# Expert weights of w1 and w3 read as runs of 8 KB, with strided columns in the transposes of tokens

## The chip, the cores and the metric

The kernel runs on one core of one Trainium2 chip. The metric is the device time of one launch in microseconds. Before the change it is 2671.28 us, the median of 3 runs (2666.35 to 2671.68).

## The reference, cut to what matters

One layer of a hybrid decoder on 512 tokens of width 2048, float32: a mixer (stick-breaking attention beside a gated delta rule), then a mixture of 32 experts of which each token uses two. The change concerns the experts only:

```python
def expert_block(args):
    xb, e = args                                   # xb: a block of up to 128 tokens x 2048
    hid = jax.nn.silu(xb @ w1[e]) * (xb @ w3[e])   # w1, w3: 32 x 2048 x 512
    return hid @ w2[e]                             # w2: 32 x 512 x 2048
```

The sum over the 2048 input features (or over the 512 hidden features for w2) can be taken in any order, as long as weights and activations agree on which feature stands on which of the 128 partitions in which step.

## The kernel before

The kernel is a row of stages: setup, input projection, attention, delta rule, output projection, routing, experts. The routing stage makes a list of items, one for each expert and, where an expert has over 128 tokens, one more for each further block. Here 32 items run, from about 1430 us to the end.

An item is 12 chunks of weights. A chunk is 1 MB, 128 partitions x 4 rows x 512 columns: four chunks of w1 (gate), four of w3 (up), four of w2 (down, each 512 of the 2048 output columns). In the steady loop the order of chunks is four of w3, two of w1 of the next item, the four of w2, and the last two of w1 of the next item (`PLACES`, L1489). Each chunk passes through four engines. SP's DMA queue loads it into one of the six slots of `e_raw` (`load`, L1508 to L1511) as soon as DVE has released the slot. ScalarE (ACT) rounds it into `e_hi` (L1580), VectorE (DVE) writes the remainder to `e_lo` (L1637), which also releases the slot, and TensorE (PE) runs 12 matmuls on it: four row groups times three products, hi x hi, hi x lo and lo x hi (L1727 to L1729). `e_hi` and `e_lo` have three slots each.

The weights are the moving operand of these matmuls. The stationary operand is the item's tokens (`e_xh`, `e_xl`) or its hidden tile (`e_hh`, `e_hl`), 128 columns at a time, with the features on the partitions. They get there by transposes on PE: GpSimd gathers the item's tokens by indirect DMA into `e_xg` (128 tokens x 2048), PE turns 16 squares of it (`transpose_x`, L1716 to L1723) in four groups of four, and ACT and DVE split the result. The hidden tile `e_hid` (128 x 512) is turned the same way in four squares (L1776). In a transpose the data is the stationary operand, that is what a weight load (LDWEIGHTS) reads, and the identity is the moving one. The result of an item is scattered with addition into the output by GpSimd (L1562).

Which feature lies on which partition is set by three views (L1833 to L1835), `(k p) n`: partition p of step k holds row 128k + p of the weight matrix. A chunk of w1 or w3 is then 512 neighbouring rows, and each of its 128 x 4 pieces is one row of 2 KB. The transposes match: square f takes columns 128f to 128f + 127 of the tokens. The first four chunks of w1 are loaded in the routing stage (L1248), ahead of the expert stage.

Of the kernel before, what the change touches and what calls it, by code (L numbers as in the profile page):

```python
# [28 lines left out]
P = 128  # L29
# [3 lines left out]
KT = D // P  # L33
# [9 lines left out]
KC = 4  # L43
# [4 lines left out]
FE = 512  # L48
# [1137 lines left out]
def route_stage(nc, s, io, x2, tab_pos, tab_val, items, e_raw, e_raw_in):  # L1186

    NL = NG + NE
    with ExitStack() as ctx:
# [47 lines left out]
        ps = s.ps  # L1237

        @block.sync
        def _(sp):  # L1240
            sp.dma_start(wr[:, :, 0:NG], io.w_group.rearrange("(k p) n -> p k n", p=P)).then_inc(w_in, 16)
            sp.dma_start(wr[:, :, NG:NL], io.w_expert.rearrange("(k p) n -> p k n", p=P)).then_inc(w_in, 16)
            sp.dma_start(bias[:, 0:NG], io.b_group.broadcast_to([P, NG])).then_inc(w_in, 16)
            sp.dma_start(bias[:, NG:NL], io.b_expert.broadcast_to([P, NE])).then_inc(w_in, 16)
            sp.dma_start(w2row[:], io.norm2_row.broadcast_to([P, D])).then_inc(norm_in, 16)

            for ch in range(4):
                sp.dma_start(e_raw[:, ch], io.w1_v[:, 0, ch * KC:(ch + 1) * KC, :]).then_inc(e_raw_in[ch], 16)  # L1248
            for t in range(NT):
                sp.wait_ge(xnd, t + 1)  # L1250
                sp.dma_start(io.xn[t * P:(t + 1) * P, :], xn[:, t, :]).then_inc(stored, 16)

            sp.dma_start(io.out.rearrange("(t p) d -> p t d", p=P), x2[:]).then_inc(stored, 16)
            sp.wait_ge(stored, NT * 16 + 16)
# [187 lines left out]
def expert_stage(nc, s, io, tab_pos, tab_val, items, raw, raw_in, spare):  # L1442
# [7 lines left out]
    with ExitStack() as ctx:  # L1450
# [12 lines left out]
        xg = [sb(f"e_xg{u}", [P, D]) for u in range(2)]  # L1463
# [3 lines left out]
        hid = sb("e_hid", [P, FE])  # L1467
# [15 lines left out]
        ps = s.ps  # L1483
        G, U, XB, HB, YB, TB = 0, 1, 2, 4, 5, 7
# [20 lines left out]

        @block.sync
        def _(sp):
            def load(k, q, src):  # L1508
                n = slot_of(q, E_RAW)
                sp.wait_ge(lo_done[n], before(k, q, E_RAW) + AHEAD)  # L1510
                sp.dma_start(raw[:, n], src.rearrange("p e k n -> p (e k) n")).then_inc(raw_in[n], 16)  # L1511

            def pair(i, final):
                for u in range(2):
                    k = i * 2 + u
                    up, gate_next, down = PLACES[final and u == 1]
                    e = item(sp, 1, k, NE - 1)
                    e_next = item(sp, 1, k + 1, NE - 1) if gate_next else None
                    for q in range(len(up) + len(gate_next) + len(down)):
                        if q in up:  # L1520
                            c = up.index(q)
                            load(k, q, io.w3_v[:, bass.ds(e, 1), c * KC:(c + 1) * KC, :])
                        elif q in gate_next:
                            c = gate_next.index(q)
                            load(k, q, io.w1_v[:, bass.ds(e_next, 1), c * KC:(c + 1) * KC, :])
                        else:
                            c = down.index(q)
                            load(k, q, io.w2_v[:, bass.ds(e, 1), :, c * FE:(c + 1) * FE])

            full = full_pairs(sp)  # L1530
            with sp.Fori(0, full) as i:
                pair(i, False)
            pair(full, True)
# [171 lines left out]
        @block.tensor  # L1705
        def _(pe):
            def table(k, code, first):
                pe.wait_ge(sel_done, k + 1)
                if not first:
                    pe.wait_ge(slot_done, k)  # L1710
                for t in range(NT):
                    mm = nc.tensor.matmul(ps[:, TB, 0:2], sel[:, t, :], tab_val[:, bass.ds(code, 1), t, :].rearrange(  # L1712
                        "p c v -> p (c v)"), start=t == 0, stop=t == NT - 1)
                mm.then_inc(tab_mm, 1)

            def transpose_x(k, u, r, n_rows, fresh=False):  # L1716
                if r == 0:
                    pe.wait_ge(rows_in[u], n_rows)
                if not fresh:
                    pe.wait_ge(xlo_done, k * XR + (r - 1))  # L1720
                for j in range(4):
                    f = 4 * r + j
                    tp = nc.tensor.transpose(ps[:, XB + r % 2, j * P:(j + 1) * P], xg[u][:, f * P:(f + 1) * P], s.ident[:])  # L1723
                tp.then_inc(xt_mm, 1)

            def three(out, a_hi, a_lo, b_hi, b_lo, first, last):
                nc.tensor.matmul(out, a_hi, b_hi, start=first, stop=False)  # L1727
                nc.tensor.matmul(out, a_lo, b_hi, start=False, stop=False)  # L1728
                return nc.tensor.matmul(out, a_hi, b_lo, start=False, stop=last)  # L1729

            def chunk(k, q, bank, a_hi, a_lo, c, n_chunks):

                n, m = slot_of(q, E_RAW), slot_of(q, SPLIT)
                pe.wait_ge(lo_done[n], before(k, q, E_RAW) + 1 + AHEAD)
                for j in range(KC):
                    f = c * KC + j
                    mm = three(ps[:, bank, :], a_hi[:, f, :], a_lo[:, f, :], hi[:, m, j], lo[:, m, j],
                               f == 0, f == n_chunks * KC - 1)
                mm.then_inc(mm_done[m], 1)

            for u in range(2):
                table(u, item(pe, 0, u, PAD_CODE), u == 0)
            for r in range(XR):
                transpose_x(0, 0, r, 16, fresh=r < 2)
            pe.wait_ge(xlo_done, XR)
            for c in range(PRE):
                chunk(0, c - PRE, G, xT_hi[0], xT_lo[0], c, PRE)
                if c:
                    transpose_x(1, 1, c - 1, 16)
            transpose_x(1, 1, XR - 1, 16)  # L1750

            def pair(i, final):
                for u in range(2):
                    k = i * 2 + u
                    n_rows = i * 16 + 32
                    up, gate_next, down = PLACES[final and u == 1]
                    for q in range(len(up) + len(gate_next) + len(down)):
                        if q in up:
                            chunk(k, q, U, xT_hi[u], xT_lo[u], up.index(q), 4)
                        elif q in gate_next:  # L1760
                            if q == gate_next[0]:
                                pe.wait_ge(silu_done, k + 1)
                                pe.wait_ge(xlo_done, k * XR + 2 * XR)
                            chunk(k, q, G, xT_hi[1 - u], xT_lo[1 - u], gate_next.index(q), 4)
                        else:
                            c = down.index(q)
                            if c == 0:
                                pe.wait_ge(hl_done, k + 1)
                            if c >= 2:
                                pe.wait_ge(y_done, k * 4 + (c - 1))  # L1770
                            chunk(k, q, YB + c % 2, hT_hi, hT_lo, 0, 1)

                        if q == (gate_next or up[3:])[0]:
                            pe.wait_ge(hid_done, k + 1)
                            for j in range(KC):
                                tp = nc.tensor.transpose(ps[:, HB, j * P:(j + 1) * P], hid[:, j * P:(j + 1) * P], s.ident[:])  # L1776
                            tp.then_inc(ht_mm, 1)
                        elif not final and q == up[1]:
                            table(k + 2, item(pe, 0, k + 2, PAD_CODE), False)
                        elif not final and q == gate_next[1]:  # L1780
                            transpose_x(k + 2, u, 0, n_rows)
                            transpose_x(k + 2, u, 1, n_rows)
                        elif not final and q in down[:2]:
                            transpose_x(k + 2, u, 2 + down.index(q), n_rows)

            full = full_pairs(pe)
            with pe.Fori(0, full) as i:
                pair(i, False)
            pair(full, True)


# [29 lines left out]
def views(io, a):  # L1821
# [8 lines left out]
    io.w_o_v = a["w_o"].rearrange("l (k p) n -> p (l k) n", p=P)  # L1830
    io.w_group, io.w_expert = a["w_group"][0], a["w_expert"][0]
    io.b_group, io.b_expert = a["b_group"], a["b_expert"]
    io.w1_v = a["w1"][0].rearrange("e (k p) n -> p e k n", p=P)  # L1833
    io.w3_v = a["w3"][0].rearrange("e (k p) n -> p e k n", p=P)
    io.w2_v = a["w2"][0].rearrange("e (k p) n -> p e k n", p=P)  # L1835
    io.proj_qkv = io.proj[0:TILE_GQ].rearrange("(g e) p t -> p g e t", g=3)
    io.proj_gdn = io.proj[TILE_GQ:TILE_GZ].rearrange("(g e) p t -> p g e t", g=3)
    io.proj_z = io.proj[TILE_GZ:].rearrange("e p t -> p e t")
# [30 lines left out]
```

## Time and profile before

| | |
|---|---|
| Median of 3 runs | 2671.28 us |
| Span of the profiled execution | 2670.6 us |
| PE busy | 2396.4 us (90%) |
| Weight loads (PEld) busy | 1960.1 us (73%) |
| DVE busy | 1524.1 us (57%) |
| ACT busy | 1312.6 us (49%) |
| Loads of e_raw | 384 of 1 MB, 12.1 us from issue to landing |

The profile is of one execution. PE is the matmul side of TensorE, PEld its weight loads, which run beside matmuls. The granted clock (PEclk) is given in tenths in the slices and as a number in the stretches. Shares are averages over stages with different limits, so what a change in one stage is worth is read from that stage. The profile's line numbers are those of the code shown here.

### The profile page before, as it was taken

How to read it: one execution, taken by the hardware profiler on the slowest of the kernel's cores; microseconds unless marked ns; L12 is line 12 of the kernel's file. 1: busy time of each engine (PE TensorE's matmuls, PEld its weight loads, DVE VectorE, ACT ScalarE, POOL GpSimd, SP SyncE). 2: the span in 40 equal slices, each digit the busy share in tenths (PEclk: the TensorE clock that was granted, in tenths of full speed). 3: DMA queues.
4: the chain of work that ended last, by engine and by line, in shares of the span. 5: the costliest groups of instructions: out<-in, count | busy, mean ns of one | idle time of the engine just before them, and what ended most of it. 6: DMA issues, size and time to landing. Idle time of an engine off the chain costs nothing. (4 is left out here: it accounts for less than half of the span.)

```text
span 2670.6 us, 31559 instructions
## 1 busy us (share of the span) xinstructions
PE 2396.4 (90%) x11386; PEld 1960.1 (73%) x11387; DVE 1524.1 (57%) x1526; ACT 1312.6 (49%) x1241; POOL 254.5 (10%) x198
## 2 busy tenths in 40 slices
PE   6999999998875887779974999999999999999996
PEld 5888888886543777667864788877887777777885
DVE  4222222221447557522225888888888888888885
ACT  4212221211643433321132777777777777777775
POOL 0000000000004124300001011000110011000100
PEclk9999999999986888889986999999999999999999
DMA  5343333331111000042153999999999999999995
GB/s 190 116 137 114 123 126 110 126 110 51 52 55 48 24 24 0 1 173 79 63 206 104 318 361 359 353 342 340 357 345 342 353 346 354 349 343 357 357 355 191
DMA packets 270671, 544.29 MB, mean 204 GB/s; under 512 B 21955, under 2 KB 22054, under 8 KB 266278
## 3 DMA queue, kind: packets, MB, share of 16 engines
q1 hardware_dynamic: 257078, 508.05, 54.7%
q0 software_dynamic: 13552, 35.69, 4.2%
q8 instruction: 26, 0.43, 0.1%
q14 instruction: 15, 0.12, 0.0%
HBM read 537.37 MB, written 56.62 MB: 222 GB/s over the span
## 5 line engine op out<-in xcount | busy, mean ns | idle before, releaser
L1637 DVE TENSOR_TENSOR e_lo<-e_raw,e_hi 128x2048 fp32r<-128x2048 f32 x384 | 874.5, 2287 | 76.4 <-ACT e_hi L1580 75.5
L1580 ACT CAST e_hi<-e_raw 128x2048 fp32r<-128x2048 f32 x384 | 734.3, 1913 | 188.8 <-DMA e_raw<-in_w 127.3
L1727 PE MATMUL ps<-e_hi,e_xh 128*128 128x512 f32 x1024 | 409.5, 400 | 27.0 <-DVE e_lo L1637 25.6
L1729 PE MATMUL ps<-e_lo,e_xh 128*128 128x512 f32 x1024 | 401.8, 392 | 0.0
L1728 PE MATMUL ps<-e_hi,e_xl 128*128 128x512 f32 x1024 | 400.5, 391 | 0.0
L322 DVE TENSOR_TENSOR w_lo<-w_raw,w_hi 128x2048 fp32r<-128x2048 f32 x56 | 128.3, 2292 | 470.5 <-ACT w_hi L287 470.5
L345 PE MATMUL ps<-hT_hi,w_hi 128*128 128x512 f32 x896 | 349.5, 390 | 6.5 <-DVE w_lo L322 6.5
L346 PE MATMUL ps<-hT_lo,w_hi 128*128 128x512 f32 x896 | 349.1, 390 | 0.0
L347 PE MATMUL ps<-hT_hi,w_lo 128*128 128x512 f32 x896 | 349.0, 390 | 0.0
L287 ACT ACTIVATE w_hi<-w_raw 128x2048 fp32r<-128x2048 f32 x56 | 107.2, 1916 | 467.3 <-PE ps L347 465.5
L1727 PEld LDWEIGHTS ps<-e_hi,e_xh 128*128 128x128 f32 x1024 | 193.3, 189 | 76.3 <-issue 24.2
L1729 PEld LDWEIGHTS ps<-e_lo,e_xh 128*128 128x128 f32 x1024 | 193.0, 188 | 42.7
L1728 PEld LDWEIGHTS ps<-e_hi,e_xl 128*128 128x128 f32 x1024 | 193.7, 189 | 37.5
L1727 PE MATMUL ps<-e_hi,e_hh 128*128 128x512 f32 x512 | 208.1, 407 | 9.2 <-DVE e_lo L1637 6.7
L1729 PE MATMUL ps<-e_lo,e_hh 128*128 128x512 f32 x512 | 200.6, 392 | 0.0
L1728 PE MATMUL ps<-e_hi,e_hl 128*128 128x512 f32 x512 | 199.6, 390 | 0.0
L345 PEld LDWEIGHTS ps<-hT_hi,w_hi 128*128 128x128 f32 x896 | 168.6, 188 | 41.6 <-DVE w_lo L322 6.6
L347 PEld LDWEIGHTS ps<-hT_hi,w_lo 128*128 128x128 f32 x896 | 168.5, 188 | 35.1
L346 PEld LDWEIGHTS ps<-hT_lo,w_hi 128*128 128x128 f32 x896 | 168.6, 188 | 35.0
L1562 POOL DMA_INDIRECT out<-x,e_row_i x32 | 62.3, 1946 | 768.6 <-ACT x L1591 768.6
L1179 PE MATMUL ps<-o_hi,mix_hi 128*128 128x512 f32 x256 | 102.1, 399 | 22.1 <-DVE o_lo L1156 22.1
L1727 PEld LDWEIGHTS ps<-e_hi,e_hh 128*128 128x128 f32 x512 | 96.2, 188 | 32.4 <-issue 13.0
(297 smaller groups left out, 3004.2 us busy)
## 6 DMA issues: line engine op xcount, KB each, us to landing
e_raw<-in_w SPq DMA_DIRECT2D x384, 1024.0 KB, 12.1
w_raw<-in_w_in SPq DMA_DIRECT2D x56, 1024.0 KB, 5.2
o_raw<-in_w_o SPq DMA_DIRECT2D x16, 1024.0 KB, 5.2
proj_scratch<-p_stage POOLq DMA_DIRECT2D x14, 1024.0 KB, 8.8
s_qkv<-proj_scratch SPq DMA_DIRECT2D x8, 768.0 KB, 4.9
d_raw<-proj_scratch SPq DMA_DIRECT2D x8, 768.0 KB, 4.6
xs<-in_x SPq DMA_DIRECT2D x4, 1024.0 KB, 10.0
x<-in_x POOLq DMA_DIRECT2D x1, 4096.0 KB, 16.5
```

The lines of the kernel that those rows point to most:

```text
L287: nc.scalar.activation(hi[:, ch % 2], raw[:, ch % RAW], ACT.Copy).then_inc(hi_done, 1)
L322: nc.vector.tensor_tensor(lo[:, ch % 2], raw[:, ch % RAW], hi[:, ch % 2].bitcast(F32), ALU.subtract).then_inc(lo_done, 1)
L345: nc.tensor.matmul(out, hi[:, ch % 2, k, w], hT_hi[:, kt, :], start=kt == 0, stop=False)
L346: nc.tensor.matmul(out, hi[:, ch % 2, k, w], hT_lo[:, kt, :], start=False, stop=False)
L347: mm = nc.tensor.matmul(out, lo[:, ch % 2, k, w], hT_hi[:, kt, :], start=False, stop=kt == KT - 1)
L1179: nc.tensor.matmul(out, mix_hi[:, kt, tok], hi[:, ch % 2, k], start=kt == 0, stop=False)
L1562: pool.indirect_dma_start(out=io.out, out_offset=bass.IndirectOffsetOnAxis(ap=row_i[u][:, 0:1], axis=0), in_=y[u][:], in_offset=None, boun ...
L1580: nc.scalar.copy(hi[:, m], raw[:, n]).then_inc(hi_done, 1)
L1637: nc.vector.tensor_tensor(lo[:, m], raw[:, n], hi[:, m].bitcast(F32), ALU.subtract).then_inc(lo_done[n], 1)
L1727: nc.tensor.matmul(out, a_hi, b_hi, start=first, stop=False)
L1728: nc.tensor.matmul(out, a_lo, b_hi, start=False, stop=False)
L1729: return nc.tensor.matmul(out, a_hi, b_lo, start=False, stop=last)
```

## The change

The three views of the expert weights become `(p k) n`: partition p holds neighbouring rows, 16 of w1 and w3 (16p to 16p + 15) and 4 of w2. A chunk of w1 or w3 takes four of a partition's 16 rows, which lie together in memory, and is loaded with both sides flattened, so that each partition reads one run of 8 KB; the runs of neighbouring partitions lie 32 KB apart. A chunk of w2 is still 128 x 4 pieces of 2 KB, of other rows than before. To match, square f of the tokens takes the columns f, f + 16, f + 32 and so on (a step of 64 bytes), and square j of the hidden tile the columns j, j + 4, j + 8 and so on (a step of 16 bytes). The number of instructions, the order of each engine, the slots and the waits stay as they were.

```diff
 # routing stage, SP
             for ch in range(4):
-                sp.dma_start(e_raw[:, ch], io.w1_v[:, 0, ch * KC:(ch + 1) * KC, :]).then_inc(e_raw_in[ch], 16)
+                sp.dma_start(e_raw[:, ch].rearrange("p k n -> p (k n)"), io.w1_v[:, 0, ch * KC:(ch + 1) * KC, :].rearrange("p k n -> p (k n)")).then_inc(e_raw_in[ch], 16)
...
 # expert stage, SP
+            def flat(tile):
+                return tile.rearrange("p k n -> p (k n)")
+
+            def wide(tile):
+                return tile
+
+            def rows(view, e, c):
+                return view[:, bass.ds(e, 1), c * KC:(c + 1) * KC, :].rearrange("p e k n -> p (e k n)")
+
+            def load(k, q, src, shape):
                 n = slot_of(q, E_RAW)
                 sp.wait_ge(lo_done[n], before(k, q, E_RAW) + AHEAD)
-                sp.dma_start(raw[:, n], src.rearrange("p e k n -> p (e k) n")).then_inc(raw_in[n], 16)
+                sp.dma_start(shape(raw[:, n]), src).then_inc(raw_in[n], 16)
...
-                            load(k, q, io.w3_v[:, bass.ds(e, 1), c * KC:(c + 1) * KC, :])
+                            load(k, q, rows(io.w3_v, e, c), flat)
...
-                            load(k, q, io.w1_v[:, bass.ds(e_next, 1), c * KC:(c + 1) * KC, :])
+                            load(k, q, rows(io.w1_v, e_next, c), flat)
...
-                            load(k, q, io.w2_v[:, bass.ds(e, 1), :, c * FE:(c + 1) * FE])
+                            load(k, q, io.w2_v[:, bass.ds(e, 1), :, c * FE:(c + 1) * FE].rearrange("p e k n -> p (e k) n"), wide)
...
 # expert stage, PE, transpose_x
-                    tp = nc.tensor.transpose(ps[:, XB + r % 2, j * P:(j + 1) * P], xg[u][:, f * P:(f + 1) * P], s.ident[:])
+                    tp = nc.tensor.transpose(ps[:, XB + r % 2, j * P:(j + 1) * P], xg[u][:, bass.ds(f, P, step=KT)], s.ident[:])
...
 # expert stage, PE, hidden tile
-                                tp = nc.tensor.transpose(ps[:, HB, j * P:(j + 1) * P], hid[:, j * P:(j + 1) * P], s.ident[:])
+                                tp = nc.tensor.transpose(ps[:, HB, j * P:(j + 1) * P], hid[:, bass.ds(j, P, step=KC)], s.ident[:])
...
 # views
-    io.w1_v = a["w1"][0].rearrange("e (k p) n -> p e k n", p=P)
-    io.w3_v = a["w3"][0].rearrange("e (k p) n -> p e k n", p=P)
-    io.w2_v = a["w2"][0].rearrange("e (k p) n -> p e k n", p=P)
+    io.w1_v = a["w1"][0].rearrange("e (p k) n -> p e k n", p=P)
+    io.w3_v = a["w3"][0].rearrange("e (p k) n -> p e k n", p=P)
+    io.w2_v = a["w2"][0].rearrange("e (p k) n -> p e k n", p=P)
```

## Rows read from the trace of the kernel before

**Rows 1.** The page's 40 slices of the span: PE, DMA share, GB/s moved.

```profile
PE   6999999998875887779974999999999999999996
...
DMA  5343333331111000042153999999999999999995
GB/s 190 116 137 114 123 126 110 126 110 51 52 55 48 24 24 0 1 173 79 63 206 104 318 361 359 353 342 340 357 345 342 353 346 354 349 343 357 357 355 191
```

**Rows 2.** Stretches of the expert stage; columns as in the first line.

```profile
core 0: us, PE busy (x) PEld busy (x) DVE busy (x) ACT busy (x) POOL busy (x), PEclk, DMA share, GB/s
1800.00:1840.00 40.00, 36.58 (x175) 29.84 (x174) 31.84 (x27) 28.14 (x23) 2.99 (x2) 1.00 0.98 333
2525.37:2561.63 36.26, 36.26 (x176) 29.86 (x174) 31.72 (x26) 28.30 (x22) 4.04 (x2) 1.00 1.03 365
1480.00:2645.00 1165.00, 1133.11 (x5335) 926.68 (x5334) 986.31 (x795) 876.74 (x682) 109.61 (x61) 1.00 1.00 348
```

**Rows 3.** Source view of L1615: count, ns min/median/max, first and last start.

```profile
L1615 ACT ACTIVATE e_act<-ps x32: 590/598/601, 1470.5 to 2628.6; 128x512 f32<-128x512 f32 x32
```

**Rows 4.** Waits of 1480:2645: who waited for whom, total us, times, longest.

```profile
ACT e_hi L1580 <- DMA e_raw<-in_w: 127.3, 77, 4.7
...
DVE e_lo L1637 <- ACT e_hi L1580: 72.0, 120, 2.9
...
PE ps L1727 <- DVE e_lo L1637: 25.4, 21, 1.9
```

**Rows 5.** The chain that ended last, 1800:1850: start us, us, what.

```profile
1803.99 17.42 DMA e_raw<-in_w
```

**Rows 6.** DMA view of 1480:2645: packets; queues with MB, share; issues, us to landing.

```profile
DMA packets 204951, 405.86 MB, mean 348 GB/s; under 512 B 12766, under 2 KB 12766, under 8 KB 202972
...
q1 hardware_dynamic: 196158, 389.57, 94.5%
q0 software_dynamic: 8784, 16.18, 5.4%
...
e_raw<-in_w SPq DMA_DIRECT2D x371, 1024.0 KB, 12.1
```

**Rows 7.** DMA view of 3:13 (x loads), then 20:26 (w_in loads).

```profile
DMA packets 583, 4.25 MB, mean 425 GB/s; under 512 B 64, under 2 KB 64, under 8 KB 64
...
DMA packets 1165, 2.32 MB, mean 387 GB/s; under 512 B 32, under 2 KB 32, under 8 KB 1165
```

**Rows 8.** The page's DMA issues: KB each, median us to landing.

```profile
w_raw<-in_w_in SPq DMA_DIRECT2D x56, 1024.0 KB, 5.2
o_raw<-in_w_o SPq DMA_DIRECT2D x16, 1024.0 KB, 5.2
```

**Rows 9.** Timeline of transposes and weight loads (start us, us), and their groups.

```profile
1530.86 0.60 PE L1723 MATMUL ps<-ident,e_xg 128*128 128x128 f32 x4
...
1523.72 0.60 PE L1776 MATMUL ps<-ident,e_hid 128*128 128x128 f32 x4
...
1523.49 0.58 PEld L1776 LDWEIGHTS ps<-ident,e_hid 128*128 128x128 f32 x4
...
L1723 PE MATMUL ps<-ident,e_xg 128*128 128x128 f32 x480 | 67.4, 273 | 3.2 <-DVE e_xl L1652 2.0 <-DMA e_xg<-xn_scratch,e_next_i 1.0
...
L1723 PEld LDWEIGHTS ps<-ident,e_xg 128*128 128x128 f32 x480 | 56.7, 140 | 17.4 <-DVE e_xl L1652 6.3 <-issue 1.4
```

**Rows 10.** Groups of the routing stage on DVE: count, busy us, mean ns.

```profile
L1383 DVE TENSOR_SCALAR tab_pos<-posm 128x128 f32<-128x128 f32 x4 | 0.8, 261 | 0.0
...
L1648 DVE TENSOR_SCALAR e_next_i<-ps 128x1 uint32<-128x1 f32 x3 | 0.4, 148 | 0.0
L1373 DVE TENSOR_TENSOR tab_val<-gm 128x128 f32<-128x128 f32 x1 | 0.4, 386 | 0.0
...
L1368 DVE TENSOR_TENSOR M<-M 128x128 f32<-128x128 f32 x1 | 0.3, 291 | 0.0
```

**Rows 11.** The group of L1641 in 1480:2645, contiguous reads of 128 values.

```profile
L1641 DVE TENSOR_SCALAR e_sel<-slot,tab_pos 128x128 f32<-128x128 f32 x116 | 25.2, 279 | 0.0
```

More of the change, by code:

```diff
@@ L1507, in _ @@
         def _(sp):
-            def load(k, q, src):
+            def flat(tile):
[5 more added lines that the diff above has]
+            def load(k, q, src, shape):
                 n = slot_of(q, E_RAW)
                 sp.wait_ge(lo_done[n], before(k, q, E_RAW) + AHEAD)
-                sp.dma_start(raw[:, n], src.rearrange("p e k n -> p (e k) n")).then_inc(raw_in[n], 16)
+                sp.dma_start(shape(raw[:, n]), src).then_inc(raw_in[n], 16)
             def pair(i, final):
```

## The prediction

> **What bounds the kernel now.** I read the page's slices first. From the 24th slice to the last but one two digits stand at the top together: PE at 9 and the DMA share at 9, with 340 to 361 GB/s moved [rows 1]. Everything the change touches lies there, in the expert stage, about 1165 us of 2670.6. So the question is which of the two comes last. The table by stretch answers it. From 1480 to 2645 us the PE is busy 1133.11 of 1165.00 us at granted clock 1.00 (the 2.4 GHz level), with the DMA share at 1.00: PE lacks 31.9 us, DMA lacks nothing [rows 2]. One item where PE never waits takes 36.26 us; the stretch 1800 to 1840 shows the other case, PE 36.58 of 40.00 us, where the DMA engines are just as busy but deliver 333 instead of 365 GB/s [rows 2]. The activation that occurs once per item runs 32 times, first at 1470.5 and last at 2628.6 us: 1158.1/31 = 37.36 us an item [rows 3]. So an item costs 1.1 us more than PE alone needs.
>
> The waits name the supplier. PE waits 25.4 us for the DVE subtraction of a weight chunk, but that is only the last link: ACT waits 127.3 us (77 times) for the DMA of e_raw, and DVE waits for ACT [rows 4]. The chain that ended last shows the sequence in one starved item: 17.42 us of DMA stand in it in one piece, from one issue to the landing [rows 5]. Loads land 12.1 us after issue in the median, though one alone would need about 3 us: they queue behind each other, which is bandwidth and not latency [rows 6]. DVE (986 us busy of 1165) and ACT (877 us) are far from their ends [rows 2].
>
> **What the change does, part by part.**
>
> *Loads of w1 and w3 (8 of the 12 loads of an item).* A load of 1 MB goes from 512 runs of 2 KB to 128 runs of 8 KB; bytes, count and slots stay. The rows hold a comparison of the two sizes: at the start of the kernel the stretch of x loads, nearly all 8 KB runs (583 packets, 4.25 MB), moved 425 GB/s, and the stretch of w_in loads, all 2 KB, moved 387, both with the engines full [rows 7]. That is 9% less time per byte (387/425 = 0.911). The loads of e_raw are 389 of 406 MB in the stage [rows 6], two thirds of them w1 and w3, so 0.64 of all bytes gain: the DMA time of an item becomes 37.36 x (1 - 0.64 x 0.089) = 35.2 us, below PE's 36.26. PE becomes the bound if the gain on these loads is over (1 - 36.26/37.36)/0.64 = 4.6%; half of what the rows show suffices. Most of the 31.9 us then goes. Not all: the rate is uneven. PE needs 348 x 37.36/36.26 = 359 GB/s; the worst stretch had 333, which becomes 353. I leave 4 us for such stretches: **-28 us**. Bounds: 0 (no gain) and -31.9 (every wait gone). I take a value near the full gain because the threshold is half the measured difference.
>
> *Spread of the addresses.* Before, one load of w1 is one contiguous megabyte; after, partitions read 32 KB apart. Pitch alone has no visible price here: loads of w_in (rows 28.1 KB apart) and of w_o (rows 8 KB apart) both land in 5.2 us [rows 8]. I take 0. Against: the gathers and scatters, which move rows of 8 KB one by one, take 5.4% of the engines' time for 16.18 MB, 62 ns per KB, where the 2 KB loads take 94.5% for 389.57 MB, 45 ns per KB [rows 6]; these also hold small packets and accumulation, so they are a poor comparison, but they are the only 8 KB transfers in this stage. Worst end: the w1 and w3 loads don't get faster.
>
> *Loads of w2.* Still 2 KB runs, the same bytes in another order: 0 by the same rows. The four first loads of w1 in the routing stage are issued some 60 us ahead of their use: nothing waits for them, 0.
>
> *Transposes with strided columns.* 512 transposes of gathered tokens (a column every 64 bytes) and 128 of the hidden tile (every 16 bytes), 20 an item. The data is the stationary operand, so what changes is the weight load. Its time is not hidden: four transposes take 0.60 us, so with 0.273 us for one they start 109 ns apart, less than the 140 ns of one weight load, which overlap in part [rows 9]; the load of 128 columns, 0.85 ns each, sets the pace, not the matmul. The first load of a group is hidden: it starts at 1523.49, its transpose at 1523.72, so it may grow by 90 ns for free. That leaves 3 of 4, or 480 transposes, on PE's path: **each 10 ns per load costs 4.8 us of the span**. No strided weight load stands in the trace before. The nearest rows are those of the DVE with 128 values per partition [rows 10]. Low end: L1383 reads with a step of 128 bytes and takes 261 ns, the contiguous L1641 279 ns [rows 11]: no penalty. High end: L1373 writes with a step of 32 bytes and takes 386 ns against 291 for L1368, the same sum written contiguously: +95 ns. I go by L1383, because it reads, as the weight load does, and its rate, (261 - 148)/128 = 0.88 ns a value with the 148 ns of the one-value L1648 taken off, is nearly the pace the weight load needs: 0.03 ns x 128 = 4 ns, x 480 = **+2 us**. A gain is excluded: nothing of the step is taken away. The end above is 480 x 95 ns = +46 us.
>
> A rule speaks against this. The Trainium skill, Advanced Engine Details and Errata, section Memory Cachelines, says that SBUF has lines of 16 bytes, that at least two hits on a line are needed to absorb the latency, and that a different line at each access costs a penalty. Both new steps touch a new line with every column, so by the rule the weight loads slow down. L1383 does so too and shows nothing, L1373 shows 95 ns; so the trace agrees in one place and not in the other, and the rule stands below as the first rival.
>
> *Order and waits.* No wait and no instruction is added or moved, PE's program order and SP's queue are the same.
>
> **Sum.** 2670.6 - 28 + 2 = 2644.6 us of span. The median of the runs, 2671.28, is 0.7 above this execution: **2645 us**.
>
> **The rivals.**
>
> 1. *The strided weight load becomes the new bound (slower).* Place: L1723 and L1776. Price: +95 ns a load as at L1373 gives +46 us of PE time. The item then costs PE 36.26 + 46/32 = 37.7 us, more than DMA takes now, so all 31.9 us of DMA wait are covered whether or not the loads get faster: 2671 + 46 - 32 = 2685. If a column took twice its time, +109 ns: 480 x 0.109 = 52, and 19 ns for each of the 160 first loads of a group, 3 more: 2671 + 55 - 32 = 2694. It decides from 31.9/480 = 66 ns a load. For it: L1373, and that the load is exposed. Against it: L1383. Chance 0.27; time 2690. This is what the skill's rule on lines would do here.
>
> 2. *A partial penalty*, about half of 95 ns: +23 - 32 = 2662. Chance 0.11.
>
> 3. *The loads do not get faster* (the 62 ns per KB of the indirect transfers, or the rate is set by memory and not by runs): the 31.9 us stay, 2671 to 2673. Chance 0.08. For it: the 333 GB/s with full engines at 1800 us, a slowness that no run length explains. Against it: 425 against 387.
>
> 4. *The spread addresses slow the loads.* With DMA already at share 1.00 each per cent on 0.64 of the bytes costs 7.5 us: over 2680. Chance 0.04.
>
> **How the numbers follow.** The forecast has 0.50, with its own range 2636 to 2656. About 0.2% is what a measurement of this kernel can tell from no change, that is 2666 to 2677. Faster: 0.50 and most of rival 2, 0.59. Same: rival 3 and the rest, 0.11. Slower: rival 1 and the most of rival 4, 0.30. The range must reach into rival 1, else it holds only 0.6: 2636 to 2696.
>
> **What would show it.** Step one: in the stage DMA share below 1.00, ACT's 127.3 us for e_raw under 30, landing well under 12.1 us. Step two: PE idle in the stage under 6 us, items 36.3 us apart throughout. Step three: L1723's and L1776's weight loads at 140 ns, transposes 109 ns apart. If that step reads 200 ns or more, rival 1 has it. If landing stays near 12 us with PE idle near 32, it is rival 3. The forecast is wrong if either the step between transposes grows by over 20 ns or the 8 KB loads gain under 4.6%.

## The result: 0.5% slower, and the profile after

| | before | after |
|---|---|---|
| Median | 2669.62 us (4 runs, 2666.35 to 2671.68) | 2681.07 us (4 runs, 2679.55 to 2686.11) |
| Ratio, 95% interval | | 1.0047 (1.0032 to 1.0061) |
| Span of the profiled execution | 2670.6 us | 2679.8 us |

2645 us and faster was forecast. The time lies inside the range of 2636 to 2696, but on the other side of no change. The kernel before has one run more here than ahead of the prediction, so its median has moved from 2671.28 to 2669.62. The lines of the code have moved: L1580, L1637, L1723, L1727 and L1776 of before are L1589, L1646, L1732, L1736 and L1785 now.

Who waited for whom in the expert stage of the kernel after, 1480 to 2655 us; [rows 4] are the same lines before:

```profile
PE ps L1732 <- DMA e_xg<-xn_scratch,e_next_i: 30.0, 14, 3.9
...
PE ps L1736 <- DVE e_lo L1646: 0.9, 1, 0.9
...
ACT e_hi L1589 <- PE ps L1738: 126.3, 156, 1.7
```

The supply of weights is cured: PE's wait for e_lo falls from 25.4 to 0.9 us, and ACT no longer waits for e_raw (127.3 us before) but for PE. In its place stands a wait that took 1.0 us in the trace before: PE waits 30.0 us, 14 times, for the gather of the tokens.

The stretches of after (columns as in [rows 2]), then the DMA view of 1480 to 2645 beside [rows 6]:

```profile
1480.00:2655.00 1175.00, 1141.28 (x5333) 945.25 (x5332) 990.75 (x796) 876.74 (x681) 126.60 (x61) 0.99 0.97 345
1745.00:1755.00 10.00, 7.13 (x30) 5.66 (x29) 7.51 (x6) 4.26 (x4) 0.00 (x0) 0.83 1.00 379
```

```profile
DMA packets 110176, 405.24 MB, mean 348 GB/s; under 512 B 12748, under 2 KB 12748, under 8 KB 76710
...
q1 hardware_dynamic: 101384, 388.97, 92.0%
q0 software_dynamic: 8784, 16.18, 5.7%
...
e_raw<-in_w SPq DMA_DIRECT2D x371, 1024.0 KB, 8.4
...
e_xg<-xn_scratch,e_next_i POOLq DMA_INDIRECT x30, 9.5
```

The same gather line in 1480 to 2645 us of the kernel before:

```profile
e_xg<-xn_scratch,e_next_i POOLq DMA_INDIRECT x30, 8.0
```

PE lacks 1175.00 - 1141.28 = 33.7 us. That stretch is 10 us longer than that of before; over the same 31 items, shown further down, PE is idle for 31.6 us now and was for 29.6: not less. The loads land in 8.4 us and not 12.1, the gathers in 9.5 and not 8.0. The queue of the weight loads spends 92.0% for 388.97 MB, before 94.5% for 389.57: 2.5% less engine time per byte. And the granted clock, 1.00 throughout before, is 0.99, with 0.83 in the ten microseconds around the end of one of the long waits.

The chain of work that ended last around that wait (start us, us, what):

```profile
1724.96 13.12 DMA out<-x,e_row_i
1738.58 0.73 issue
1739.31 10.11 DMA e_xg<-xn_scratch,e_next_i
1749.53 1.49 PE ps L1732 x8
1751.02 0.43 PE ps L1736
1751.45 0.43 PE ps L1737
```

This is the new bound, and it starts an item earlier: the scatter of the last item lands after 13.12 us, only then does GpSimd issue the next gather, which lands after 10.11 us, and PE needs the tokens right behind the second w1 chunk of the item. The eight transposes then take 1.49 us, and matmuls follow 0.43 us apart where 0.23 is usual: the clock had fallen to its lower level (1.2 GHz) in the wait. In general the scatters are not slower than before: they land after 10.7 us in the median and after 10.5 before.

### The profile page after: what moved, and what is told of

Same layout as the page of the kernel before. It is cut to its first block and busy times, and to the rows that moved or that the text cites. A ratio compares the mean times of both kernels' runs of the same rounds, so it can differ in the third digit from the quotient of the medians.

```text
span 2679.8 us, 31559 instructions
## 1 busy us (share of the span) xinstructions
PE 2403.8 (90%) x11386; PEld 1978.7 (74%) x11387; DVE 1527.5 (57%) x1526; ACT 1313.0 (49%) x1241; POOL 271.8 (10%) x198
## 2 busy tenths in 40 slices
DMA packets 172367, 544.29 MB, mean 203 GB/s; under 512 B 21955, under 2 KB 22054, under 8 KB 135206
## 5 line engine op out<-in xcount | busy, mean ns | idle before, releaser
L1646 DVE TENSOR_TENSOR e_lo<-e_raw,e_hi 128x2048 fp32r<-128x2048 f32 x384 | 873.1, 2288 | 68.2 <-ACT e_hi L1589 67.1
L1589 ACT CAST e_hi<-e_raw 128x2048 fp32r<-128x2048 f32 x384 | 734.8, 1914 | 130.4 <-PE ps L1738 130.0
L1736 PE MATMUL ps<-e_hi,e_xh 128*128 128x512 f32 x1024 | 408.8, 399 | 8.3 <-DVE e_lo L1646 6.9
L1736 PEld LDWEIGHTS ps<-e_hi,e_xh 128*128 128x128 f32 x1024 | 193.3, 189 | 51.6 <-DVE e_lo L1646 12.0
L1736 PE MATMUL ps<-e_hi,e_hh 128*128 128x512 f32 x512 | 211.7, 414 | 2.9 <-DVE e_hl L1702 2.1
L1179 PE MATMUL ps<-o_hi,mix_hi 128*128 128x512 f32 x256 | 102.1, 399 | 22.3 <-DVE o_lo L1156 22.3
L1736 PEld LDWEIGHTS ps<-e_hi,e_hh 128*128 128x128 f32 x512 | 98.8, 193 | 23.3 <-DVE e_hl L1702 2.2
```

What stands on the lines that cost most here:

```text
L1179: nc.tensor.matmul(out, mix_hi[:, kt, tok], hi[:, ch % 2, k], start=kt == 0, stop=False)
L1589: nc.scalar.copy(hi[:, m], raw[:, n]).then_inc(hi_done, 1)
L1646: nc.vector.tensor_tensor(lo[:, m], raw[:, n], hi[:, m].bitcast(F32), ALU.subtract).then_inc(lo_done[n], 1)
```

## Experiments

Ratios are to the kernel before, run beside each on the same chip, with 95% intervals. The numbers of waits, clocks and landings are of one profiled execution of each.

### What of the change costs: the turned columns or the loads (plain_turns)

```diff
-xg[u][:, bass.ds(f, P, step=KT)]          # L1732
+xg[u][:, f * P:(f + 1) * P]
-hid[:, bass.ds(j, P, step=KC)]            # L1785
+hid[:, j * P:(j + 1) * P]
```

> The changed kernel with the transposes reading contiguous columns again (L1732 and L1785), loads as changed. Left out on purpose: tokens and hidden features no longer stand on the partitions of their weights, so the sums are of other pairs; the amount of work is the same. Theory S (the strided weight loads are what costs the 10 us): the time falls to 2640 to 2650 us, PE's wait for the gather goes too. Theory Q (indirect transfers take turns with bigger packets and arrive late; the stride costs PE only some 4 us): the wait for e_xg at L1732 stays at 25 to 35 us and the time is 2674 to 2679.

Measured: 2674.53 us, ratio 1.0000 (0.9990 to 1.0009).

```profile
PE ps L1732 <- DMA e_xg<-xn_scratch,e_next_i: 27.3, 12, 4.1
```

The weight loads of the same run's token transposes:

```profile
L1732 PEld LDWEIGHTS ps<-ident,e_xg 128*128 128x128 f32 x480 | 58.8, 144 | 43.8 <-issue 32.3 <-DVE e_xl L1661 2.5
```

The wait for the gather is there without any strided column (27.3 us), so the stride does not make it. The weight loads of the token transposes are back at 144 ns; in the kernel after:

```profile
L1732 PEld LDWEIGHTS ps<-ident,e_xg 128*128 128x128 f32 x480 | 67.5, 195 | 42.7 <-issue 35.8 <-DVE e_xl L1661 0.2
...
L1785 PEld LDWEIGHTS ps<-ident,e_hid 128*128 128x128 f32 x128 | 20.3, 204 | 3.4 <-DVE e_hid L1699 1.2
```

The 0.5% between the two ratios (1.0047 and 1.0000) is more than the steps between transposes explain; see below.

### Run length, address and queue (runs_2k, runs_4k, near_8k, apart_2k, half_4k)

runs_2k and runs_4k ask for the same rows in four pieces of 2 KB or two of 4 KB:

```diff
-.rearrange("p e k n -> p (e k n)")
+.rearrange("p e k n -> p (e k) n")                    # runs_2k
+.rearrange("p e (h k) n -> p (e h) (k n)", k=2)       # runs_4k
```

> The changed kernel with its new row order and strided transposes, but the loads of w1 and w3 as 512 runs of 2 KB again. Theory Q (the size of the packet decides who waits): PE waits for e_lo again, 22 to 32 us, and for e_xg under 3 us; gathers land in about 8.0 us, loads in about 12; time 2670 to 2676. Rival A (the new addresses, rows 32 KB apart, slow the gathers and scatters): the wait for e_xg stays near 30 us, gathers land in 9.5 us, time about 2681.

> The changed kernel with the loads of w1 and w3 as 256 runs of 4 KB. Theory Q: the gather lands between 8.0 and 9.5 us, the waits of PE are split, 5 to 15 us for e_xg and 5 to 15 us for e_lo, time 2660 to 2678. Rival A: as with 8 KB, 30 us for e_xg and 2681.

Measured: 2682.96 us, 1.0035 (1.0021 to 1.0049), and 2677.47 us, 1.0020 (1.0011 to 1.0030). Neither tells the theories apart, since neither did what its edit says. The packets of runs_2k over the whole span:

```profile
DMA packets 172367, 544.29 MB, mean 203 GB/s; under 512 B 21955, under 2 KB 22054, under 8 KB 135206
```

135206 under 8 KB is the number of the kernel after; before it is 266278. Pieces that are adjacent on both sides were joined into packets of 8 KB here, whatever the access pattern said. Both are repeats of the kernel after, on the chip of plain_turns: they wait 33.2 and 24.0 us for e_xg. Their ratios, 1.0035 and 1.0020, show how far the same loads and transposes scatter, further than the intervals of single runs say.

Layouts that cannot be joined, or that keep 8 KB and change the address:

```diff
-"e (p k) n -> p e k n"                                # after: 8 KB runs, 32 KB apart
+"e (c p k) n -> p e c k n", k=KC                      # near_8k: 8 KB runs, a load is one contiguous MB
+view[:, bass.ds(e, 1), bass.ds(c, KC, step=4), :]     # apart_2k: rows 16p + c + 4j, 2 KB runs
+"e (c h p k) n -> p e (c h) (k n)", h=2, k=2          # half_4k: two 4 KB runs
```

The token transposes take their columns to match (steps of 16, 64 and 8 bytes).

> The changed kernel with another layout: partition p holds rows 512c + 4p to 512c + 4p + 3 in chunk c, so each partition still reads one run of 8 KB, but a load of w1 or w3 is one contiguous megabyte as in the kernel before (runs 8 KB apart and not 32). The token transposes step by 4 columns (16 bytes) and not 16. Theory Q (packets of 8 KB make the gather late): wait for e_xg 20 to 35 us, time 2674 to 2684. Rival A (the spread of the addresses): the wait falls under 5 us and the time to 2640 to 2660. The group of weight loads at L1732 tells whether a step of 16 bytes costs as much as one of 64: 195 ns if it does.

> The changed kernel, with chunk c of w1 and w3 made of the rows 16p + c, + 4, + 8, + 12: 2 KB runs 8 KB apart, which cannot be merged into longer packets; the token transposes still step by 64 bytes. Packets in the stage go back to about 203000 under 8 KB. Theory Q: gathers land in about 8.0 us, PE's wait for e_xg under 4 us, its wait for e_lo 20 to 32 us, time 2672 to 2680 (as before plus the strided weight loads). Rival A: e_xg stays near 30 us, time 2681 or more.

> Rows dealt so that a partition's four rows of a w1 or w3 chunk are two runs of 4 KB half a megabyte apart, which cannot be merged (runs_4k was merged to 8 KB); tokens are transposed with a step of 2 columns (8 bytes). Theory Q with packets of 4 KB between the two measured sizes: the gathers land in 8.3 to 9.0 us, the wait of PE for e_xg 5 to 18 us, for e_lo 5 to 18 us, time 2668 to 2678. Rival (a threshold, or chance from run to run): one of the two waits at 25 us or more and the other under 3. The weight loads of the token transposes: under 195 ns if the 16-byte line matters, since two columns then share a line; 195 or more if any step costs the same.

Measured: near_8k 2681.10 us, 1.0037 (1.0023 to 1.0052); apart_2k 2684.30 us, 1.0051 (1.0034 to 1.0068); half_4k 2670.02 us, 0.9997 (0.9987 to 1.0007). PE's waits in 1480 to 2645 us, one fence for each in this order:

```profile
PE ps L1732 <- DMA e_xg<-xn_scratch,e_next_i: 25.1, 13, 3.0
PE ps L1736 <- DVE e_lo L1646: 0.9, 1, 0.9
```

```profile
PE ps L1736 <- DVE e_lo L1646: 26.7, 20, 3.2
PE ps L1732 <- DMA e_xg<-xn_scratch,e_next_i: 2.3, 2, 1.9
```

```profile
PE ps L1732 <- DMA e_xg<-xn_scratch,e_next_i: 11.4, 10, 2.1
PE ps L1736 <- DVE e_lo L1646: 6.3, 5, 1.8
```

The address is cleared: near_8k reads contiguous megabytes as before and waits 25.1 us for the gather; apart_2k spreads its rows as far as the kernel after and waits 2.3. The size of the packet goes with who waits, and by degrees (the address and the step of the columns change too, but near_8k and after differ in both and agree):

| packets of w1, w3 | kernel | wait for e_xg | wait for e_lo |
|---|---|---|---|
| 2 KB | before | 1.0 | 25.4 |
| 2 KB | apart_2k | 2.3 | 26.7 |
| 4 KB | half_4k | 11.4 | 6.3 |
| 8 KB | near_8k | 25.1 | 0.9 |
| 8 KB | after | 30.0 | 0.9 |

Why the gather is late can be seen in one of them. The indirect queue's line in 1740 to 1744 us of the kernel before, and in 1743 to 1750 us of the kernel after, the same gather:

```profile
q0 software_dynamic: 144, 0.16, 11.4%
```

```profile
q0 software_dynamic: 144, 0.16, 6.5%
```

The same 144 packets and 0.16 MB lie within 4 us before and within 7 us after, at the same work for the engines (11.4% of 4 us and 6.5% of 7 us are both 0.46 us). This pair is more marked than most: over the gathers of the stage the packets of one lie within 3.3 us before and 4.5 after, in the median, and the landing goes from 8.0 to 9.5. Most of the packets are tiny (rows that an item does not have), so bytes don't set their pace. The Trainium skill (DMA: Bandwidth & Descriptors, section Queues, rings and completion order) says that each DMA engine takes turns between its queues a packet at a time, where a packet there is typically some 9 to 17 descriptors and so more than one packet of the profile. By that rule a turn of the weight queue lasts longer when its pieces are of 8 KB and a turn holds as many of them, and this trace agrees with it in direction. The turns themselves were not made visible, and two comparisons below go against a simple form of it: with the gather issued early it lands in 8.6 us beside 2 KB (early_before) and 8.8 beside 8 KB (early_8k), and with nothing but tiny packets left in it in 7.1 beside 2 KB (norows_before) and 6.5 beside 8 KB (norows_8k), there beside a weight queue that is not always full. So it is shown that the gathers of the changed kernel land later; how the packets do it stays open.

A slower gather is also not the whole of it. Taken gather by gather, PE came to its first transposes 1.9 us behind the landing before and 0.1 us ahead of it after, in the mean. Of these 2.1 us, 1.4 are the later landing (8.1 us from the issue before, 9.5 after) and 0.7 are PE, which, no longer held up by its weights, comes 9.4 us behind the issue and not 10.0.

### Taking the late gather away (early_8k, early_before)

```diff
 # GpSimd, item k
   gather(k + 2, u)
+  pool.wait_ge(scattered[1 - u], ...)    # of item k - 1
+  pool.sem_inc(y_free[1 - u], 1)
   pool.wait_ge(y_done, k * 4 + 4)
   ... scatter(k) ...
-  pool.wait_ge(scattered[u], i * 16 + 16)
-  pool.sem_inc(y_free[u], 1)
```

> The changed kernel; GpSimd issues the gather of item k+2 before it waits for the landing of the scatter of item k-1 (the wait and the release of y move behind the gather). Theory Q: the chain scatter, gather, transposes is what stops PE; the gather is issued up to 6 us earlier, the wait for e_xg falls from 30 to under 5 us, the clock stays at 1.00, and as the loads have bandwidth to spare the time is 2640 to 2655. Rival B (the DMA engines as a whole are the bound, whoever is named): the waits turn up again at e_lo, time 2668 to 2680.

> The kernel before with only the gather issued ahead of the scatter's wait. Before, PE waits 1.0 us for the gather, so by theory Q this gains next to nothing: 2668 to 2672. If it gains as early_8k did against the changed kernel (12 us), the order of GpSimd matters by itself, 2655 to 2662.

Measured: early_8k 2668.84 us, 0.9982 (0.9968 to 0.9997); early_before 2671.92 us, 1.0005 (0.9993 to 1.0017). GpSimd in 1700 to 1790 us of early_8k, then PE's waits and the sums in 1480 to 2645 us:

```profile
1736.10 2.24 POOL L1553 DMA_INDIRECT e_xg<-xn_scratch,e_next_i  x1 [9.24 <-DVE e_next_i L1660]
```

```profile
PE ps L1739 <- DVE e_lo L1649: 13.7, 16, 2.1
PE ps L1735 <- DVE e_xl L1664: 5.5, 8, 1.6
```

```profile
1480.00:2645.00 1165.00, 1142.74 (x5355) 944.69 (x5355) 990.44 (x799) 879.92 (x684) 127.71 (x61) 1.00 0.98 349
```

The gather is issued at 1736.10 and not at 1739.31, and what it waits for now is DVE's list of rows. No wait for the gather is left and the clock is at 1.00. With 8 KB this is worth 12 us between the medians of after and early_8k (9 and 14 us against runs_4k and runs_2k on its own chip), with 2 KB nothing: the order on GpSimd costs only where the gather is slow. But the time does not fall to 2650: 13.7 us of waiting for e_lo come back, with loads of 8 KB, and PE lacks 22.3 us. Both theories are half right: the chain is what made the changed kernel slower, as theory Q has it, but the bandwidth to spare that it counted on is not there, as rival B has it.

### What the DMA engines can deliver (hh_before, hh_8k, norows_before, norows_8k)

hh: the early gather, and one product of three, so that PE is out of the way; the result is less precise. norows: the bound of the indirect transfers is 0 and not T - 1, so that only the token in row 0 is moved and the output lacks the experts' part.

```diff
-nc.tensor.matmul(out, a_hi, b_hi, start=first, stop=False)     # hh
-nc.tensor.matmul(out, a_lo, b_hi, start=False, stop=False)
-return nc.tensor.matmul(out, a_hi, b_lo, start=False, stop=last)
+return nc.tensor.matmul(out, a_hi, b_hi, start=first, stop=last)
...
-bounds_check=T - 1      # norows, gather and scatter
+bounds_check=0
```

> The kernel before, gather issued ahead of the scatter's wait, and with only one of the three products (high times high) in the expert matmuls: the two others are left out, so the result has lower precision. PE needs about 13 us an item less, so that the DMA engines alone set the pace: this measures what 2 KB packets can deliver. By the rows of before (share 1.00, 348 GB/s) items of about 36 to 37 us and 348 to 360 GB/s; time about 2650.

> The same with the changed loads: what 8 KB packets can deliver. If the 9% of the prediction hold for these loads, the stage moves 368 to 375 GB/s and the time is 55 to 65 us below hh_before. If the stage rate gains only what the queue's share shows (2.5% for all bytes), 355 to 360 GB/s and 25 to 30 us less. If the memory sets the rate, no difference.

> The kernel before, with the bound of the gathers and scatters set so that only the token in row 0 is moved: nearly all token rows are left out, so the tokens are zeros and the output lacks the experts' part; every instruction and every weight load stays. Theory R (what starves an item is the traffic of its rows, not the weights alone): the waits of PE for e_lo fall from 25 to under 5 us, all items take 36.3 us, time 2636 to 2642, DMA share about 0.97. Against it (2 KB loads alone cannot feed PE): waits stay over 20 us and the time over 2660.

> The changed kernel with the same rows left out. Theory R: no wait for e_xg and none for e_lo, time 2640 to 2648, over norows_before by the strided weight loads alone (3 to 10 us); DMA share lower than in norows_before, which gives the cost per byte of the two sizes with nothing beside them: 0.90 to 0.92 against 0.95 to 0.97 if two thirds of the bytes are 9% cheaper.

Measured: 2660.38 us (0.9958, 0.9941 to 0.9975) and 2652.41 us (0.9929, 0.9905 to 0.9953) with one product; 2635.18 us (0.9863, 0.9843 to 0.9883) and 2634.70 us (0.9861, 0.9839 to 0.9883) without the rows. The stretch 1480 to 2620 us of hh_before and hh_8k:

```profile
1480.00:2620.00 1140.00, 772.74 (x2315) 518.50 (x2315) 971.71 (x787) 848.73 (x675) 131.66 (x60) 0.68 1.01 353
```

```profile
1480.00:2620.00 1140.00, 783.45 (x2323) 528.19 (x2321) 975.47 (x790) 850.66 (x677) 135.31 (x60) 0.68 0.98 355
```

With two thirds of PE's expert matmuls gone the kernel is only 0.4% faster: the DMA engines alone need nearly as long as the whole kernel. And 8 KB packets move 355 GB/s, with the engines' share at 0.98, where 2 KB packets move 353 at 1.01; the expectation put the 9% of the prediction at 55 us or more, there are 8.

The once-per-item activation of norows_before and norows_8k, and the share of the load queue in 1480 to 2620 us:

```profile
L1615 ACT ACTIVATE e_act<-ps x32: 591/600/603, 1470.2 to 2596.2; 128x512 f32<-128x512 f32 x32
```

```profile
q1 hardware_dynamic: 196105, 389.46, 97.1%
```

```profile
L1624 ACT ACTIVATE e_act<-ps x32: 588/600/602, 1469.2 to 2597.6; 128x512 f32<-128x512 f32 x32
```

```profile
q1 hardware_dynamic: 101570, 389.31, 95.4%
```

Without the tokens' rows the 2 KB loads feed PE without a gap: (2596.2 - 1470.2)/31 = 36.32 us an item, where the whole kernel needs 37.36. So it takes the rows of gathers and scatters, 16.18 MB in 5.4% of the engines' time, to tip some items over; 2 KB runs by themselves do not. The 8 KB loads bring the share of the load queue from 97.1 to 95.4%, not to the 90 to 92% that had been expected, and nobody needs it here: items take (2597.6 - 1469.2)/31 = 36.40 us. The difference of 0.08 us an item, 2.5 us in 31, is what the strided weight loads cost PE where nothing else interferes, as far as one profile of each can tell.

### Columns in order, with everything else (early_sorted), and repeats

```diff
 # early_8k, with plain transposes; routing stage, DVE:
-out=xn[:, t, :], in0=x2[:, t, :], in1=w2row[:]
+each side .rearrange to "r k p": in0, in1 from "r (p k)", out from "r (k p)"
 # routing weights "(p k) n -> p k n"; DVE writes hid as "r (j p) -> r p j"
```

> Loads of 8 KB and the early gather of early_8k, but no strided weight load: the routing stage writes the normalised tokens in the order of features that the weights need (a strided read on DVE, four times), the routing weights are read in the same order, and DVE writes the hidden tile in its order, so both kinds of transposes read contiguous columns. By the difference between the changed kernel and plain_turns (0.35 to 0.45% with the same loads) the weight loads go back to 140 ns and the time is 2656 to 2664, 0.3 to 0.5% faster than before. If the stride costs only what the step between transposes shows (some 4 us), 2662 to 2668.

> The changed kernel itself once more, on the same chip as half_4k, for the spread of its waits and its time: 2678 to 2686, a wait for e_xg of 25 to 35 us. Should it fall to 2672 to 2675, the difference to plain_turns is within what builds and chips scatter, and the strided loads cost only the 3 us that the step shows.

> The 4 KB runs of half_4k with the early gather of early_8k. In half_4k 11.4 us of waiting for the gather and 6.3 us for e_lo are left; the early gather takes the first away, some of it returns at e_lo as in early_8k (13.7 us). Theory Q: wait for e_xg under 2 us, for e_lo 12 to 18 us, time 2662 to 2668, about 0.2% faster than before and level with early_8k.

> early_8k on the same chip, for the comparison and for its interval: 0.998 of the kernel before, 2664 to 2669; the wait for e_xg stays under 1 us.

Measured: early_sorted 2669.63 us, 0.9989 (0.9973 to 1.0005); after_again 2681.55 us, 1.0046 (1.0029 to 1.0062), with 27.1 us for e_xg; early_half 2671.10 us, 0.9996 (0.9985 to 1.0007), slower than expected; early_8k_again 2667.34 us, 0.9983 (0.9968 to 0.9999). In the order of early_half and early_8k_again, PE's largest wait:

```profile
PE ps L1739 <- DVE e_lo L1649: 17.4, 16, 1.9
```

```profile
PE ps L1739 <- DVE e_lo L1649: 17.3, 15, 2.8
```

early_sorted has its weight loads back at 140 ns and is no faster than early_8k. That does not clear the stride by itself, since the sorting has a price of its own: in the profiles its 31 items take 1148.3 us for 1150.8 of early_8k, 2.5 us less, but its first item comes at 1476.3 us and not at 1471.6, as the four strided reads of DVE in the routing stage take 3.8 us each and not 2.4. The changed kernel repeats at 1.0046. With runs_2k (1.0035) and runs_4k (1.0020) that makes four measurements of the same loads and transposes, all slower than before, by 0.2 to 0.5%. Of the versions that leave nothing out, early_8k is the only one whose interval lies below 1, twice, by 0.17 to 0.18%: beside that scatter at the limit of what can be told here, and small beside what was hoped for.

## Why the prediction was wrong

**The wait that was to go went.** Share, landing and waits of the loads moved as its first step says: 25.4 to 0.9 us at PE, ACT's 127.3 us gone, the queue of loads shorter.

**"Most of the 31.9 us then goes" is the step that failed.** It set the DMA engines as one rate against PE as one rate, and did not ask which wait ends last at each place once the loads are in time. "No wait is added or moved" was true of the program and not of its timing. The gather stood in the trace before with 1.0 us, that is, just in time, behind a chain of scatter, landing and gather that spans two thirds of an item. After the change it landed 1.5 us later in the median, PE came to it sooner, and 14 times PE had to wait, up to 3.9 us and 30.0 us in all, where 25.4 us of waiting for e_lo had gone. No rival named it. early_8k shows that this chain is what made the changed kernel slower: with the gather issued earlier the ratio falls from 1.0047 to 0.9982.

**"9% less time per byte" was mis-sized.** 425 against 387 GB/s came from two short stretches at the start. In the stage the queue of loads spends 2.5% less per byte, which is 3.7% on the two thirds that were changed: under the 4.6% that the prediction itself needed, which was one of its two signs of being wrong. With PE out of the way the rate rose from 353 to 355 GB/s. With the gather's wait gone, in early_8k, PE still lacks 22.3 us in the stage, where the prediction left under 6.

**The uneven rate was not explained, and should have been.** The prediction left 4 us for the stretch where full engines deliver 333 GB/s, and called it a slowness that no run length explains. norows_before shows that the long items go when the rows of gathers and scatters go, which would have pointed to the indirect queue, and so to the gather. It does not show how: in 1800 to 1840 us of the kernel before that queue takes 5.6% of the engines' time, in the undisturbed item 4.2%, a difference of under 1 us, while the weight loads take 4% more engine time per byte (92.4% of 40 us for 12.75 MB, 98.7% of 36.26 us for 12.82).

**The strided weight loads: the 2 us were right, the reading of them was not.** 0.08 us an item in norows are 2.5 us. But the text said that 200 ns or more would mean the first rival. The loads read 195 and 204 ns and that rival does not hold: the recorded time of a load grew by 55 and 65 ns, but four transposes in a row went only from 0.60 us to 0.61 (tokens) and 0.63 (hidden tile). How far after and plain_turns really are apart stays open. Between their ratios it is 0.5%, but between plain_turns and the two repeats on its own chip it is 0.35 and 0.2%, and the loads' 2.5 us are 0.1%; both wait alike for the gather in their profiles. That of plain_turns is of an execution of 2681.20 us, the longest of its ten with a median of 2674.53, so it says little about the median.

**Where the 9.2 us of span come from.** The 31 items from the first to the last once-per-item activation (1470.5 to 2628.6 us before, 1469.9 to 2636.6 after):

```profile
1470.50:2628.60 1158.10, 1128.46 (x5309) 923.30 (x5310) 981.55 (x798) 872.21 (x680) 109.61 (x61) 1.00 1.00 350
```

```profile
1469.90:2636.60 1166.70, 1135.13 (x5309) 940.67 (x5310) 984.72 (x798) 872.54 (x679) 126.90 (x61) 0.99 0.97 347
```

They hold the same 5309 matmuls. The 8.6 us that they take longer are 1.9 us of idle PE (31.6 for 29.6) and 6.7 us of busy PE (1135.13 for 1128.46). Of these 6.7 the strided loads are 2.5, by norows. The rest fits matmuls at a lower clock. Of 116 stretches of ten microseconds between 1480 and 2640 us none of before has a clock under 1.00; of after it is six, the neighbours 2350 and 2360 among them:

```profile
1750.00:1760.00 10.00, 10.00 (x46) 8.40 (x45) 6.21 (x5) 7.65 (x9) 0.00 (x0) 0.83 0.87 327
2200.00:2210.00 10.00, 6.15 (x26) 5.32 (x27) 6.19 (x5) 3.50 (x4) 0.00 (x0) 0.83 0.92 381
2280.00:2290.00 10.00, 8.79 (x39) 7.38 (x40) 5.66 (x6) 5.90 (x7) 0.00 (x0) 0.83 0.88 324
2350.00:2360.00 10.00, 8.09 (x38) 6.67 (x37) 8.31 (x7) 5.22 (x6) 0.00 (x0) 0.89 1.03 384
2360.00:2370.00 10.00, 10.00 (x47) 8.29 (x46) 7.26 (x6) 8.19 (x8) 0.00 (x0) 0.94 0.84 297
2470.00:2480.00 10.00, 7.76 (x33) 6.20 (x32) 7.56 (x6) 4.74 (x7) 0.00 (x0) 0.83 0.93 356
```

The split is a subtraction and not a measurement: plain_turns, without a strided column, has PE busy for 1134.63 us over the same items, 6.2 more than before, with seven such stretches, and half_4k 1133.34 with one.

The kernels with every row and all three products, in 1480 to 2620 us of their profiled executions:

| kernel | longest wait of PE, us | stretches with a clock under 1.00 | ratio of the medians |
|---|---|---|---|
| before | 1.9 | 0 | |
| early_half | 1.9 | 1 | 0.9996 |
| early_before | 2.0 | 0 | 1.0005 |
| early_8k | 2.1 | 0 | 0.9982 |
| half_4k | 2.1 | 1 | 0.9997 |
| early_sorted | 2.2 | 1 | 0.9989 |
| runs_4k | 2.6 | 6 | 1.0020 |
| early_8k_again | 2.8 | 2 | 0.9983 |
| near_8k | 3.0 | 6 | 1.0037 |
| after_again | 3.1 | 7 | 1.0046 |
| apart_2k | 3.2 | 4 | 1.0051 |
| runs_2k | 3.5 | 7 | 1.0035 |
| after | 3.9 | 6 | 1.0047 |
| plain_turns | 4.1 | 7 | 1.0000 |

So the waits for the gather seem to have cost less by their sum, which is about that of the waits they replaced, than by being long: 14 waits of up to 3.9 us for 21 of up to 1.9. apart_2k shows that it need not be the gather: its waits for e_lo reach 3.2 us, and it is as slow. Why they do, with packets of 2 KB and the same sum as before, stays open; its loads take 0.8% more engine time per byte than those of before (95.0% for 388.53 MB), so the spread of the addresses, which the prediction put at 0, may have a small price. The table goes along with the mechanism, with two exceptions in its last column, plain_turns and early_8k_again; no run holds the waits and changes the clock alone, so this part of the account is argued and not shown.

## What to carry to other kernels

When a change removes the longest wait, list for each consumer the next operand that arrives just in time; an entry of 1 us in the waits was the next bound here, not a proof of slack. When the runs in one queue get longer, look at what another queue on the same engines then waits for: here the gathers of many small packets, which sit in a chain with an engine, landed in 9.5 us and not in 8.0. Measure a rate in the stage where it is to count, not where the engines have one queue and nothing else.

## What had not been expected of the hardware

- Pieces adjacent in memory and in SBUF became one packet: four pieces of 2 KB asked for in runs_2k gave the 172367 packets of the 8 KB version. To test a run length, the rows must be apart.
- A strided weight load is recorded longer at each of the three steps tried, and not by the line: 195 ns at 64 bytes and 204 at 16, for 140 to 144 with contiguous columns, and in half_4k, where two columns share 16 bytes:

```profile
L1732 PEld LDWEIGHTS ps<-ident,e_xg 128*128 128x128 f32 x480 | 69.6, 204 | 26.1 <-issue 16.0 <-DVE e_xl L1661 3.4
```

  The rule of the Trainium skill that was the first rival (Advanced Engine Details and Errata, section Memory Cachelines) has two hits on a line absorb the latency; 204 ns with two hits does not agree, and the measurement decides. Transposes go on starting close to their old pace all the same (0.61 us for four tokens' squares in the kernel after, 0.60 before).
- A long wait can cost more than its length: around the one that ended at 1749.53 the granted clock was at 0.83 over ten microseconds, and the first matmuls behind it started 0.43 us apart and not 0.23. The 21 waits of up to 1.9 us in the kernel before left it at 1.00, and the table above has the kernels between.
